# Moving a cast in ScalarE's program order: a sample's state is cast to bf16 one sample ahead of its use, no longer two

## The edit

In ScalarE's order, every cast stands one sample later. At the start of the attention stage only state 0 is cast; at each place where the cast of sample s+2 stood, that of sample s+1 stands now. Number, shape and data of the casts are as before, and no other engine's program changes.

```diff
             else:
                 cast(0)
-                cast(1)
             state_bf(h, 0)
             for n, (c, t) in enumerate(gates_at_start(h)):
                 projected(("g", h, c, t))
                 if n == 1 and h:
                     root_os(h - 1)
                 if n >= 4 and n % 2:
-                    cast(h * 16 + (n - 4) // 2 + 2)
+                    cast(h * 16 + (n - 4) // 2 + 1)
             for tb in range(8):
@@
                 if tb < 7:
                     state_bf(h, tb + 1)
                 ev(3)
-                cast(h * 16 + ss[0] + 2)
+                cast(h * 16 + ss[0] + 1)
                 ev(4)
                 ev(5)
                 if len(ss) > 1:
-                    cast(h * 16 + ss[1] + 2)
+                    cast(h * 16 + ss[1] + 1)
                 ev(6)
                 ev(7)
```

## The program it belongs to

```python
def step(s, xs):
    qd, kt, vv, bl = xs
    o = jnp.einsum('bhid,bhdv->bhiv', qd, s)                 # needs the old state
    s = jnp.exp(bl)[..., None] * s + jnp.einsum('bhjd,bhjv->bhdv', kt, vv)
    return s, o

s_final, o_inter = lax.scan(step, s0.astype(f32), (q_dec, k_tail, vc, b_last))
```

## The kernel as it stood

| what | value |
|---|---|
| time, median of 3 runs | 2902.94 us (2891.45 to 3106.01) |
| time of the profiled execution | 2894.91 us |
| span of its slowest core (core 1) | 2893.3 us |
| TensorE busy over the span | 2649.8 us (92%) |
| ScalarE busy over the span | 714.4 us (25%) |
| TensorE busy, 480 to 590 us (of 110.00) | 97.00 us |
| TensorE busy, 640 to 750 us (of 110.00) | 95.70 us |
| TensorE busy, 790 to 840 us (of 50.00) | 33.13 us |
| one cast of a state, ScalarE | 1.056 us (median of those from S0p) |

### Its profile

The page is one execution under the profiler, slowest core; times in us unless marked ns, Lnnn a source line. Parts: engine busy times, 40 slices in busy tenths (PEclk is TensorE's granted clock), DMA queues, the critical chain, the costliest instruction groups (busy, mean ns, idle before and its releaser), DMA issues.

```text
span 2893.3 us, 46026 instructions; the slowest of 8 cores (2855.3 to 2893.3 us)
## 1 busy us (share of the span) xinstructions
PE 2649.8 (92%) x17308; PEld 1295.0 (45%) x17308; DVE 1079.7 (37%) x1775; ACT 714.4 (25%) x1325; POOL 171.7 (6%) x183
## 2 busy tenths in 40 slices
PE   4999979898966999968899999988999999999998
PEld 2345544444433555533444444443444444444443
DVE  4443153534442222102311212244463653635535
ACT  4443243534452111134430000040001001010013
POOL 0000111111110000000000000000000000000000
PEclk9999989999977999999999999999999999999999
DMA  8396457576575887623337356475534435354543
GB/s 214 49 182 117 82 127 165 151 157 157 139 195 115 162 144 141 131 60 55 59 59 146 59 83 151 64 118 92 87 60 78 69 65 82 60 87 59 83 64 124
DMA packets 225316, 310.60 MB, mean 107 GB/s; under 512 B 9312, under 2 KB 168800, under 8 KB 220401
## 3 DMA queue, kind: packets, MB, share of 16 engines
q0 software_dynamic: 161712, 163.65, 38.9%
q1 hardware_dynamic: 63391, 144.03, 16.4%
HBM read 399.74 MB, written 48.74 MB: 155 GB/s over the span
## 4 chain that ended last, share of the span: by engine, by line
PE 81%; DMA 8%; ACT 3%; issue 3%; DVE 2%; SPq 1%; another core or an unknown queue 1%; DVEq 0%; ACTq 0%; POOLq 0%
PE bank L827 65%; DMA S0q<-sg_in 2%; PE bank L1143 2%; PE bank L982 2%; PE tbank L1003 2%; PE bank L1003 2%; PE tbank L982 2%; PE bank L1014 1%; PE tbank L1014 1%; PE bank L1245 1%; DMA S0p<-sg_in 1%; DMA p_x<-x_pre 1%; DMA m_x<-x_main 1%; DMA S0z<-sg_in 1%
## 5 line engine op out<-in xcount | busy, mean ns | idle before, releaser
L827 PE MATMUL bank<-hfT,wslot 128*128 128x512 bf16 (+1 forms) x3072 | 475.5, 318 | 21.8 <-DMA wslot<-w_ff 21.8
L827 PE MATMUL bank<-hT,wslot 128*128 128x512 bf16 (+1 forms) x2560 | 469.9, 344 | 3.8 <-SPq L2457 2.9
L827 PE MATMUL bank<-wslot,fT 128*128 128x512 bf16 x1920 | 422.0, 379 | 0.0
L2200 DVE TENSOR_TENSOR x<-bank,x 128x512 f32<-128x512 f32 x480 | 330.3, 691 | 92.7 <-DVE x L2200 57.4
L827 PEld LDWEIGHTS bank<-hfT,wslot 128*128 128x128 bf16 x3072 | 231.0, 98 | 266.9 <-issue 27.0
L827 PEld LDWEIGHTS bank<-hT,wslot 128*128 128x128 bf16 x2560 | 217.9, 99 | 244.2 <-issue 11.5
L827 PEld LDWEIGHTS bank<-wslot,fT 128*128 128x128 bf16 x1920 | 186.9, 98 | 225.9 <-issue 3.3
L1727 ACT ACTIVATE xs<-bank 128x512 f32<-128x512 f32 (+1 forms) x192 | 84.2, 471 | 821.0 <-PE bank L827 820.1
L2188 DVE SCALAR_TENSOR_TENSOR fT<-bank,xs 128x512 bf16<-128x512 f32 (+1 forms) x192 | 97.1, 532 | 396.7 <-ACT xs L1727 396.6
L2310 POOL DMA_DIRECT2D wslot<-w_in x70 | 69.3, 991 | 920.1 <-PE bank L827 414.6
L827 PE MATMUL bank<-oT,wslot 128*128 128x512 bf16 (+1 forms) x768 | 118.9, 317 | 0.4 <-ACT mixT L1644 0.2
(11 more groups left out here) (262 smaller groups left out, 2780.4 us busy)
## 6 DMA issues: line engine op xcount, KB each, us to landing
wslot<-w_ff POOLq DMA_DIRECT2D x31, 2048.0 KB, 17.6
wslot<-w_in POOLq DMA_DIRECT2D x16, 2048.0 KB, 18.4
u<-ub SPq DMA_DIRECT2D x256, 100.0 KB, 6.4
wslot<-w_in POOLq DMA_DIRECT2D x18, 1024.0 KB, 21.3
wslot<-w_in POOLq DMA_DIRECT2D x36, 512.0 KB, 9.8
S0p<-sg_in SPq DMA_DIRECT2D x32, 512.0 KB, 6.0
sg_s<-S0p SPq DMA_DIRECT2D x32, 512.0 KB, 4.3
S0q<-sg_in SPq DMA_DIRECT2D x24, 512.0 KB, 6.1
```

The lines of the kernel that those rows point to most:

```text
L827: ins = e.matmul(out, lhsT=l, rhs=r, start=(i == 0), stop=(i == n - 1))
L2200: e.tensor_tensor(out=x1[tb][:, cg * 512:(cg + 1) * 512], in0=pbank[B.of[key]], in1=x1[tb][:, cg * 512:(cg + 1) * 512], op=ALU.add).then_i ...
```

## Measured

The kernel now needs 0.62% less time.

The changed kernel takes 2880.34 us (median of 6 runs, 2877.73 us the lowest) against 2901.81 us for the kernel before beside it: a ratio of 0.9938, with a 95% interval of 0.9918 to 0.9957, a gain of some 18 us. The medians hold executions in which the cores of one die ran at a lower clock (one of the 6, and two of the 6 before); the ratio compares the others alone. The profiled execution has a span of 2879.1 us on its slowest core (core 7).

A forecast was written before the change was run, and what follows sets the result against it. It took TensorE to bound the kernel, but idle in attention behind ScalarE's early casts; some 35 us gained less 20 us of price gave 15 us, from about 2897 to 2882 us, 8 in 10 between 2858 and 2908.

The forecast's parts named there:

- Its reading of the cause: Attention stage: ScalarE stands 125 us before casts whose state loads have not landed, mostly hidden, while TensorE stands idle.
- TensorE's 21.2 us of waits for the gate step: Attention stage: TensorE's waits for the gate step behind a late cast, 21.2 us, all counted as gained.
- Its last-head gain: Last head: about 9 us, an estimated third of TensorE's missing 28.7 us, plus 5 of 11.6 us of cast waits.
- The price at the start of a head: Starts of three heads: cast stands behind the gate's evacuation; nine places at 1.5 us, about 14 us of new TensorE waits.
- The price in the last head: Blocks with two samples: second cast follows norm and state copy; 0.3 us on each of 20 blocks, 6 us.
- the way to the other side: Last head: late second cast joins norm, state copy and product; 2 us in each of 8 blocks, leading to about 2913 us.

## Looking back

### Why the prediction was right, and where its terms were off

**The main cause.** In the attention stage ScalarE reached the bf16 cast of a sample's state before that state's load had landed, and stood there 125 us in all; gate steps and norms queued behind the cast, and TensorE waited 21.2 us for the gate steps and 26.8 us for state updates that VectorE makes behind the norms. Placed one sample later, the cast met its load: ScalarE's waits for loads fell to 12.8 us. When the old order was run with casts that waited for no load (each cast read a tile that is always there; the sample's product with its own state is left out of the output), the kernel took 2838.42 us, 0.9779 of the kernel before, so those waits were worth some 64 us; when the new order was run in the same way it took 2876.18 us, 0.9914, barely less than the change itself (2880.34 us). The difference of these two, 39 us, is the price of the shorter lead: TensorE waits for casts that come too late (48.2 us in 22 places, 11.6 us in 3 before). The change is the balance: 64 us less this price and less some 7 us (0.9938 - 0.9914, inside the noise) that the remaining waits for loads cost is 18 us, 0.9938 of the time before (0.9918 to 0.9957).

**The net.** The prediction forecast 15 us of gain, from 2897 to 2882 us, in a range of 2858 to 2908 us; measured were 2880.34 us, some 18 us less than before by the ratio. Over the eight cores of the traces the attention stage and the step to the convolution became 13.2 us shorter; the convolution and all behind it did not move (0.1 us).

**Its reading of the cause was right.** It took TensorE's 21.2 us of waits for the gate step as gained; 19.0 us of them went, though with the new price paid heads 0 to 2 together became only 8.2 us shorter. Its last-head gain (a third of the 28.7 us that TensorE lacked, and 5 us of 11.6 us of waits for casts) made 14 us before the price of the late cast; the last head became 9.2 us shorter with that price paid. That it is a third, and not a half, no row said.

**The price at the start of a head had the right place and was too small.** It put 1.44 us, ScalarE's copy of a gate's product and the cast behind it, on nine places, 14 us. The nine waits measured 15.0 us, but with these casts put one gate earlier the three heads together became 21.2 us shorter and the kernel went to 0.9865 of the time before. The waits also lowered TensorE's granted clock: it was 0.57 in the 3 us behind one stall and 1.00 in the same stretch without the stalls, and a gate's 16 products took 4.45 us there against 2.77 us. Of the 21.2 us, 14.1 were idle time of TensorE and 6.0 were lost to the lower clock (means over the cores).

**The price in the last head was much too small.** It put 0.3 us on each of the 20 blocks that hold two samples, 6 us. In the 12 such blocks of heads 0 to 2 that came to 4.9 us of waits; in the last head TensorE waits 28.3 us for casts, in 8 places. Two of them (4.5 and 6.4 us) follow a load that landed late; the other six, 1.9 to 4.2 us each, come from ScalarE's order, as in this block of the changed kernel (timeline):

```profile
852.27 1.28 ACT L1528 ACT_TABLE_LOAD   x1
853.56 0.29 ACT L1528 ACTIVATE o_ss<-o_ss,eps_one 128x1 f32<-128x1 f32 x1
853.95 0.20 ACT L1530 ACTIVATE o_ss<-o_ss 128x1 f32<-128x1 f32 x1
854.09 1.06 ACT L1565 ACTIVATE Sbf<-S_all 128x1024 bf16<-128x1024 f32 x1
855.17 1.28 ACT L1515 ACT_TABLE_LOAD   x1
856.46 0.44 ACT L1515 ACTIVATE oT<-tbank 128x320 bf16<-128x320 f32 x1
856.79 1.05 ACT L1551 ACTIVATE S0b<-S0p 128x1024 bf16<-128x1024 f32 x1
...
857.99 0.36 PE L1055 MATMUL bankOS<-qdT,S0b 128*128 128x4 bf16 x8 [4.24 <-ACT S0b L1551]
```

Two table loads, the norm's small steps, the state copy and a gate's evacuation stand ahead of the cast; TensorE, which in this head has few projection products to do in between, waits 4.24 us. This is the way to the other side that the prediction named (2 us in each of 8 blocks); it did come, at 28.3 / 8 = 3.5 us each on the mean, and was outweighed: in the order before TensorE waited 38.4 us there, for late casts and for the state updates behind ScalarE's norm. The Trainium skill, "ScalarE: Activation LUTs", section "What ACT_TABLE_LOAD costs", gives 1283 ns for a table load, which agrees with the 1.28 us here; the 1380 ns of drain that it adds for each switch does not show, since the next instruction starts at 853.56 us, 0.01 us after the load.

**A term that was missing.** The stretch between the last head and the first product of the convolution grew by 4.2 us: TensorE waits 11.5 us for that product's load, 6.4 us before. It was no part of the sum. SyncE issues that load only after the stage's stores have landed, the last to be issued being that of the prompt rows' state. Its waits for that store, before and after:

```profile
SPq L2389 <- DMA sg_p<-S_all: 3.4, 1, 3.4
```
```profile
SPq L2388 <- DMA sg_p<-S_all: 8.7, 1, 8.7
```

Why the store took longer to land no run shows. That 2882 us came so close is in part luck: the low prices and the missing term were made up for by a gain that was also too low. Without the nine stalls of the starts, heads 0 to 2 are 29.4 us shorter than before (448.8 against 419.4 us), where 21.2 us had been counted (the waits for the gate step).

### What to carry to other kernels

In an engine that works in order, the place of an instruction that waits for a transfer is a choice between two waits: too early, and all that stands behind it waits for the transfer; too late, and its reader waits for the work ahead of it. Read both from the trace (idle time ahead of the instruction, and its reader's wait for it), and choose the place separately for each stretch: here one gate earlier at the start of a head was worth 0.7% more, and the same idea in the last head gave that head's gain back (115.2 us, against 106.9 us with the change and 116.1 us before it). To find the worth of a suspected wait, let the instruction read data that is already there: here 125 us of waits turned out to be worth 2.2% of the time, and the same done to the new order showed its price. Such a kernel leaves a part of the output out, and it frees the readers of the need for the data too, so it tells what the waits cost and not what another order wins back; the best order run here, with the casts at a head's start one gate earlier, reached 0.9865, some 39 of the 64 us.

### What the runs showed that was not expected

Short stalls of TensorE cost more than their length. With TensorE busy but for a wait of 1.68 us or less every 7 to 10 us, the granted clock fell to its lower level (1.2 GHz, half of full speed) for part of the next stretch, behind four of the nine waits on the core read closely; the nine stalls of 15.0 us in sum were worth 21.2 us. The waits for loads cost in the same way: with casts that waited for none, in the order of before, the four heads became 67.0 us shorter on the mean of the cores, of which 49.8 us were idle time of TensorE and 17.5 us work at the lower clock (half the time that it worked there; the two are read apart, hence 67.3 in sum).
